# A hybrid decoder layer: another sequence of units, other PSUM banks for sums and values, and regrouped norms and first loads

### What is the reference?

```python
z = x @ W_in                       # x: 2048 x 1024 on each core
b_gate, c_gate, u, q, k, v, qi, ki, wi, gates = split(z)
y_a = b_gate * causal_depthwise_conv3(c_gate * u)
# indexer: each query keeps its 256 best keys
score = sum_h wi[t,h] * relu(qi[t,h] . LN(ki[s]))      # 8 heads of 64, causal
y_b = softmax attention of q over the kept keys         # 8 heads, 2 kv heads of 64
mix = sum_br sigmoid(gate_br) * (y_br @ P_br) @ W_o     # the sum over branches first
h = LayerNorm(alpha * x + mix)
out = LayerNorm(alpha * h + W_down relu(W_up h)^2)
```

### Which lines change?

The list puts attention block 3 with pair 2, block 1 with pair 4, block 0 and the projections of block 3 with pair 5, and those of block 2 with pair 7. `LEAD` moves kinds of units forward in rank (positive) or back (negative): projections q, k and v back by 600 places. Sums over heads use banks 4 to 6, values banks 5 to 7. The planner counts more bytes for `pre` and `gw`. In both norms one DVE instruction computes (x - mean) * gain before the root is known; the first norm then scales on ScalarE and adds the shift on GpSimd, the second scales and adds in two halves on DVE, each half stored by itself. The constants (SyncE) and index weights (GpSimd) are issued once two of the four first pieces of x have landed.

```diff
-        if p == 3:
-            units += attention_units(0) + proj_units(2)
-        if p == 5:
-            units += attention_units(1) + proj_units(3)
+        for name, m in WITH_PAIR.get(p, ()):
+            units += {"attention": attention_units, "projections": proj_units}[name](*m)
...
-        part("pool", 1.0, [("pool", ("bis", 3 + 3 * n // 10, 3 * n % 10))], lag=2.0, mb=0.5)
+        part("pool", 1.0, [("pool", ("bis", 3 + 3 * n // 10, 3 * n % 10))], lag=2.0, mb=0.68)
...
-        part("pool", 1.0, all_on("pe", gates_all(dcs=[dc - 3]) if dc > 2 else proj_all()), lag=2.0, mb=0.5)
+        part("pool", 1.0, all_on("pe", gates_all(dcs=[dc - 3]) if dc > 2 else proj_all()), lag=2.0, mb=0.68)
...
+WITH_PAIR = {2: (("attention", (3,)),), 4: (("attention", (1,)),), 5: (("attention", (0,)), ("projections", (3,))), 7: (("projections", (2,)),)}
+AFTER_PAIRS = (("attention", (2,)), ("gates", ()), ("convolution", ()))
+LEAD = {"sc": 5, "pv": -40, "ixa": -10, "rl": -10, "ixb": -10, "q": -600, "k": -600, "v": -600, "qi": -150, "ki": 300, "kn": 300, "kit": 300, "pp": -20, "wo": -40, "lh": 5, "ln": 5, "nb": 5, "hT": 5, "pre": 20, "gw": 600, "up": -5}
-BANKS = {"sc": (0, 1, 2, 3), "ixl": (0, 1, 2, 3), "acc": (4, 5, 6, 7), "sacc": (4, 5, 6, 7)}
+BANKS = {"sc": (0, 1, 2, 3), "ixl": (0, 1, 2, 3), "acc": (5, 6, 7), "sacc": (4, 5, 6)}
...
-                rank[x.engine, u] = n - (10000 if u[0] in URGENT else 0)
+                rank[x.engine, u] = n - (10000 if u[0] in URGENT else LEAD.get(u[0], 0))
...
-            nc.scalar.activation(out=k.nn[t % 3], in_=k.xr[t % 3], func=AF.Identity, bias=mv[:, 4:5], scale=mv[:, 2:3]).then_inc(*done.on(u))
+            nc.scalar.activation(out=k.nn[t % 3], in_=k.nn[t % 3], func=AF.Identity, scale=k.mv[t % 2][:, 2:3]).then_inc(*done.on(u))
...
+            nc.vector.scalar_tensor_tensor(out=k.nn[tt % 3], in0=k.xr[tt % 3], scalar=k.mv[tt % 2][:, 0:1], in1=k.lng, op0=ALU.subtract,
+                                           op1=ALU.mult).then_inc(*done.on(("og", tt)))
...
-            nc.vector.tensor_tensor(out=ot, in0=ot, in1=k.lng, op=ALU.mult).then_inc(*done.on(("og", t)))
-            v.wait_ge(*done.now())
-            nc.vector.tensor_tensor(out=ot, in0=ot, in1=k.lnb, op=ALU.add).then_inc(*done.on(("ob", t)))
+            for half in range(2):
+                part = ot[:, half * 512:(half + 1) * 512]
+                nc.vector.scalar_tensor_tensor(out=part, in0=part, scalar=mv[:, 2:3], in1=k.lnb[:, half * 512:(half + 1) * 512], op0=ALU.mult,
+                                               op1=ALU.add).then_inc(*done.on(("ob", t, half)))
...
         elif u == ("load", "w_qi"):
+            for piece in range(2):
+                p.wait_ge(*k.x_in[0][piece].at("in"))
...
         if kind == "const":
+            for piece in range(2):
+                sp.wait_ge(*k.x_in[0][piece].at("in"))
```

More of the change, by code:

```diff
@@ L300, in all_units @@
         units += index_units(p)
-        if p == 3:
-            units += attention_units(0) + proj_units(2)
-        if p == 5:
-            units += attention_units(1) + proj_units(3)
+        for name, m in WITH_PAIR.get(p, ()):
+            units += {"attention": attention_units, "projections": proj_units}[name](*m)
         units += bisect_units(p)
-    units += [("pre",) + x for x in PRE] + attention_units(2) + attention_units(3) + gate_units() + conv_units()
+    units += [("pre",) + x for x in PRE]
+    for name, m in AFTER_PAIRS:
+        units += {"attention": attention_units, "gates": gate_units, "convolution": conv_units}[name](*m)
     units += [("load", "w_p"), ("wdn", 0), ("wdn", 1), ("wdn", 2)] + [("wup", n) for n in range(4)]
@@ L506, in parts_of @@
     elif kind == "xr":
-        part("sp", 0.55, [("act", ("ln", u[1] - 3)), ("sp", ("load", "lnp1")), ("sp", ("gs", 7, 3))], lag=2.0, mb=0.5)
+        part("sp", 0.55, [("dve", ("wo", u[1] - 3)), ("sp", ("load", "lnp1")), ("sp", ("gs", 7, 3))], lag=2.0, mb=0.5)
     elif kind == "wo":
@@ L510, in parts_of @@
         part("pe", 16 * mm(512), [("sp", ("load", "w_o"))] + [("pool", ("pp", dc, t // 4)) for dc in range(NCH)], take=[u + (0,), u + (1,)])
-        part("dve", 2.8, [("pe", u), ("sp", ("xr", t)), ("act", ("ln", t - 2))], frees=[u + (0,), u + (1,)])
+        part("dve", 4.1, [("pe", u), ("sp", ("xr", t)), ("sp", ("load", "lnp1")), ("sp", ("lh", t - 3)), ("act", ("nb", t - 3)), ("act", ("ln", t - 2))] + all_on("dve", ym_all()), frees=[u + (0,), u + (1,)])
     elif kind == "ln":
[L513 to L516, removed]
+        part("pool", 1.15, [("dve", ("wo", u[1]))])
+        part("act", 1.16, [("pool", u), ("dve", ("wo", u[1]))])
     elif kind == "lh":
-        part("dve", 1.3, [("act", ("ln", u[1])), ("sp", ("load", "lnp1"))])
-        part("pool", 2.45, [("dve", u)])
+        part("pool", 2.45, [("act", ("ln", u[1]))])
         part("sp", 0.55, [("pool", u)], lag=2.0, mb=0.5)
@@ L541, in parts_of @@
         t = u[1]
-        part("sp", 0.55, [("act", ("l2", t - 3))] if t > 2 else [("sp", ("lh", t))] + all_on("act", [("ln", x) for x in range(NT)]), lag=2.0, mb=0.5)
+        part("sp", 0.55, [("dve", ("down", (t - 3) // 4, (t - 3) % 4))] if t > 2 else [("sp", ("lh", t))] + all_on("dve", [("wo", x) for x in range(NT)]), lag=2.0, mb=0.5)
     elif kind == "down":
@@ L545, in parts_of @@
         part("pe", 64 * mm(512), all_on("dve", [("up", g, f) for f in range(NF)]) + all_on("sp", [("wdn", q) for q in range(8)]), take=[u + (0,), u + (1,)])
-        part("dve", 2.8, [("pe", u), ("sp", ("hr", 4 * g + t)), ("act", ("l2", 4 * g + t - 2))], frees=[u + (0,), u + (1,)])
+        tt = 4 * g + t
+        part("dve", 4.1, [("pe", u), ("sp", ("hr", tt)), ("dve", ("l3", tt - 2)), ("sp", ("load", "lnp2"))] + ([("sp", ("l3", tt - 3))] if tt > 2 else [("sp", ("lh", x)) for x in range(NT - 3, NT)] + [("act", ("nb", x)) for x in range(NT - 3, NT)]), frees=[u + (0,), u + (1,)])
     elif kind == "l2":
@@ L549, in parts_of @@
         part("pool", 1.15, [("dve", ("down", t // 4, t % 4))])
-        part("dve", 0.28, [("pool", u)])
-        part("act", 1.16, [("dve", u)] + ([("sp", ("l3", t - 3))] if t > 2 else [("sp", ("lh", x)) for x in range(NT - 3, NT)] + [("act", ("nb", x)) for x in range(NT - 3, NT)]))
     elif kind == "l3":
-        part("dve", 2.45, [("act", ("l2", u[1])), ("sp", ("load", "lnp2"))])
+        part("dve", 1.3, [("pool", ("l2", u[1])), ("dve", ("down", u[1] // 4, u[1] % 4))])
         part("sp", 0.55, [("dve", u)], lag=2.0, mb=0.5)
@@ L1116, in act_program @@
             t = u[1]
[L1117 to L1121, removed]
-            nc.scalar.activation(out=k.nn[t % 3], in_=k.xr[t % 3], func=AF.Identity, bias=mv[:, 4:5], scale=mv[:, 2:3]).then_inc(*done.on(u))
+            act.wait_ge(*pool.at(("rstd1", t)))
+            act.wait_ge(*dve.at(("hg", t)))
+            nc.scalar.activation(out=k.nn[t % 3], in_=k.nn[t % 3], func=AF.Identity, scale=k.mv[t % 2][:, 2:3]).then_inc(*done.on(u))
         elif kind == "nb":
@@ L1142, in act_program @@
             ps.of(u).free(done, u)
[L1143 to L1153, removed]
 def dve_program(k, units):
@@ L1160, in dve_program, with stats @@
     done, pe, act, pool = k.dve_done, k.pe_done, k.act_done, k.pool_done
-    def stats(r, st, mv, name, t, before):
+    def stats(r, st, mv, name, t):
         for q in range(2):
@@ L1166, in stats @@
         v.wait_ge(*done.now())
-        v.wait_ge(*act.at(before))
+        if name == "1":
+            v.wait_ge(*act.at(("ln", t - 2)))
+        else:
+            v.wait_ge(*done.at(("ob", t - 2, 1)))
         nc.vector.bn_aggr(out=mv[:, 0:2], in_=st[:, 0:12]).then_inc(*done.on(("var" + name, t)))
[L1170 to L1173, removed]
     def residual(t, name, alpha, banks, loaded):
@@ L1406, in dve_program @@
             residual(t, "1", 2.0 * ALPHA, u, k.xr_in[t % 3].at(("in", t)))
[L1407 to L1412, removed]
-            v.wait_ge(*k.w_in_s["lnp1"].at("in"))
-            nc.vector.tensor_tensor(out=k.nn[t % 3], in0=k.nn[t % 3], in1=k.lng, op=ALU.mult).then_inc(*done.on(u))
+            stats(k.xr[t % 3], k.st[t % 2], k.mv[t % 2], "1", t)
+            v.wait_ge(*k.w_in_s["lnp1"].at("in"))
+            v.wait_ge(*k.h_out[t % 3].at(("out", t - 3)))
+            v.wait_ge(*act.at(("nb", t - 3)))
+            v.wait_ge(*done.all(ym_all()))
+            v.wait_ge(*done.now())
+            nc.vector.scalar_tensor_tensor(out=k.nn[t % 3], in0=k.xr[t % 3], scalar=k.mv[t % 2][:, 0:1], in1=k.lng, op0=ALU.subtract,
+                                           op1=ALU.mult).then_inc(*done.on(("hg", t)))
         elif kind == "hT":
@@ L1432, in dve_program @@
             residual(tt, "2", ALPHA, u, k.hr_in[tt % 3].at(("in", tt)))
-            stats(k.xr[tt % 3], k.st[tt % 2], k.mv[tt % 2], "2", tt, ("l2", tt - 2))
-        elif kind == "l2":
-            scaled_mean(k.mv[u[1] % 2], "2", u[1])
+            stats(k.xr[tt % 3], k.st[tt % 2], k.mv[tt % 2], "2", tt)
+            v.wait_ge(*k.w_in_s["lnp2"].at("in"))
```

(36 more changed lines are left out.)

### Where does the old version spend its time?

How to read it: one execution, slowest core, us unless ns; L and a number is a source line. 1 busy time by engine, 2 the same in 40 slices (tenths; PEclk the granted TensorE clock), 3 DMA queues, 4 the chain that set the end, 5 groups by cost and what they waited for, 6 DMA issues and landing times.

```text
span 1152.5 us, 20660 instructions; the slowest of 8 cores (1140.3 to 1152.5 us)
## 1 busy us (share of the span) xinstructions
PE 1047.7 (91%) x6655; PEld 466.8 (41%) x6773; DVE 661.9 (57%) x1211; ACT 536.0 (47%) x731; POOL 327.5 (28%) x798
## 2 busy tenths in 40 slices
PE   4998779588899789999988999999999999999996
PEld 2444333233434334433333444444444444444442
DVE  1267867578687898877959878523322332233233
ACT  1387868488598965767502336410330033013200
POOL 6056656465143540000336655100000000000000
PEclk9998889798999899999998999999999999999998
DMA  9722789979379824212486778822441244125011
GB/s 136 116 38 41 109 128 154 159 131 163 111 147 165 201 75 156 47 38 108 131 270 236 248 257 273 305 92 92 147 146 73 74 153 165 48 74 183 1 47 45
DMA packets 33497, 152.19 MB, mean 132 GB/s; under 512 B 5104, under 2 KB 5360, under 8 KB 27120
## 3 DMA queue, kind: packets, MB, share of 16 engines
q1 hardware_dynamic: 26496, 115.58, 29.3%
q0 software_dynamic: 6896, 35.28, 21.5%
HBM read 152.57 MB, written 54.53 MB: 180 GB/s over the span
## 4 chain that ended last, share of the span: by engine, by line
PE 77%; DMA 6%; DVE 5%; issue 5%; ACT 4%; POOL 2%; SPq 0%; DVEq 0%; ACTq 0%; POOLq 0%
PE psum L844 39%; PE psum L1012 19%; PE psum L950 5%; PE psum L986 4%; DMA g_scr<-sgs 3%; PE psum L934 3%; PE psum L897 3%; ACT ptile L1087 2%; PE psum L914 2%; DMA sgr<-g_scr 1%; DVE ptile L1329 1%; DMA xT<-x_t 1%; ACT rtmp L1055 1%; DVE sgr L1401 1%; DMA w_gs<-w_g 1%
## 5 line engine op out<-in xcount | busy, mean ns | idle before, releaser
L844 PE MATMUL psum<-mT,wup 128*128 128x512 bf16 x1002 | 222.0, 379 | 2.4 <-ACT mT L1132 1.2
L1012 PE MATMUL psum<-w_dn,upT 128*128 128x512 bf16 x1004 | 220.6, 379 | 1.1
L1087 ACT ACTIVATE ptile<-psum 128x1024 bf16<-128x1024 f32 (+3 forms) x160 | 135.7, 891 | 43.0 <-PE psum L934 42.7
L1012 PEld LDWEIGHTS psum<-w_dn,upT 128*128 128x128 bf16 x1024 | 100.2, 98 | 120.8
L1141 ACT ACTIVATE rt<-psum 128x512 bf16<-128x512 f32 x128 | 75.9, 596 | 156.3 <-PE psum L844 153.8
L844 PEld LDWEIGHTS psum<-mT,wup 128*128 128x128 bf16 x1024 | 99.7, 98 | 119.9 <-issue 1.7
L1456 POOL TENSOR_SCALAR mv<-mv 128x1 f32<-128x1 f32 (+1 forms) x36 | 12.6, 351 | 441.9 <-DVE mv L1168 418.5
L1428 DVE TENSOR_TENSOR upT<-rt 128x512 bf16<-128x512 bf16 x128 | 57.0, 449 | 129.7 <-ACT rt L1141 129.5
L844 PE MATMUL psum<-xT,w_gs 128*128 128x512 bf16 x485 | 120.7, 389 | 9.1 <-DMA w_gs<-w_g 3.2
L1307 DVE TENSOR_SCALAR_CACHE_REDUCE junk<-score,tk 128x512 bf16<-128x512 f32 (+6 forms) x70 | 107.7, 1538 | 35.5 <-POOL tk L1503 17.8
L1181 DVE SCALAR_TENSOR_TENSOR xr<-xr,psum 128x512 f32<-128x512 f32 x64 | 42.4, 682 | 119.1 <-PE psum L1012 115.3
(11 more groups left out here) (114 smaller groups left out, 1325.4 us busy)
## 6 DMA issues: line engine op xcount, KB each, us to landing
wup<-w_up_b SPq DMA_DIRECT2D x32, 1024.0 KB, 4.9
g_scr<-sgs SPq DMA_DIRECT2D x32, 512.0 KB, 9.7
sgr<-g_scr SPq DMA_DIRECT2D x32, 512.0 KB, 5.5
w_up_b<-w_up POOLq DMA_DIRECT2D x16, 512.0 KB, 10.9
w_dn_b<-w_down POOLq DMA_DIRECT2D x16, 512.0 KB, 9.1
w_dn<-w_dn_b SPq DMA_DIRECT2D x8, 1024.0 KB, 10.2
xr<-x SPq DMA_DIRECT2D x16, 512.0 KB, 5.6
h_scr<-nn SPq DMA_DIRECT2D x16, 512.0 KB, 5.6
```

The lines of the kernel that those rows point to most:

```text
L844: i = nc.tensor.matmul(p, w(c), x[:, c, :], start=(c == 0), stop=(c == n - 1))
L1012: i = nc.tensor.matmul(b.f32, k.upT[f][:, t * 128:(t + 1) * 128], k.w_dn[f // 4][:, f % 4, half * 512:(half + 1) * 512], start=(f == 0), s ...
L1087: nc.scalar.activation(out=k.ptile[:, a % RING, :, 0:n], in_=ps.both(u + (0,), n), func=AF.Exp, scale=0.125).then_inc(*done.on(("exp", m, ...
```

### How fast was the old version?

| | before |
|---|---|
| time, median of 3 | 1153.99 us (1153.54 to 1154.81) |
| profiled execution: time; span of the slowest core | 1153.53 us; 1152.5 us |
| spans of the 8 cores | 1140.3 to 1152.5 us |
| TensorE busy | 1047.7 us (91%) |
| VectorE (DVE) / ScalarE (ACT) / GpSimd (POOL) busy | 661.9 / 536.0 / 327.5 us |
| share of the chain that ended last: PE / DMA / DVE / ACT | 77 / 6 / 5 / 4% |
| of it the stores to the gate scratch, DMA g_scr<-sgs | 3% |

### Did it help?

The edit hardly moved the run time (-0.40%).

| | before | after |
|---|---|---|
| time, median of 5 | 1153.65 us | 1149.14 us |
| ratio, 95% interval | 1 | 0.9960 (0.9944 to 0.9976) |
| profiled execution: time; span of the slowest core | 1153.53 us; 1152.5 us (core 4) | 1148.36 us; 1146.9 us (core 5) |
| spans of the 8 cores | 1140.3 to 1152.5 us | 1121.9 to 1146.9 us |
| mean of the 8 spans | 1147.0 us | 1136.4 us |

The account below looks back on a forecast made before the run. TensorE, busy 91% of the span, was taken to bound the kernel, with gains in the gaps of the first 640 us and at both ends. 8 + 1.5 + 2.5 + 1 = 13 us of 1154 gave 1141 us, range 1127 to 1153.

Parts of the forecast that it names:

- The term for the start: First input: constants and first weights no longer share queues with its first half, cutting TensorE's 15.4 us wait by 1.5 us.
- filler: Query, key and value projections, held back by the planner to fill gaps in the first 640 us; no separate size.
- The rest of the sum: Everything but the start: 8 us from gaps before 640 us, 2.5 at the kernel's end, 1 in the first norm.
- Middle: Gaps of the first 640 us: most of TensorE's 12.0 us wait behind a gate eviction goes; 8 us net, clock included.
- The mechanism for the middle: Gate stretch: gate weights wait for all projections, so gates start later and their stores meet another stretch; 8 us net.
- The end: After the aggregation: passes shrink from 5.40 to about 2.7 us and the last store is half as large; 2.5 us gained.
- The norms' terms: Both norms lose a DVE pass: 2.5 us at the kernel's end, 1 us in the first norm.
- The first norm's 1 us: First norm: one pass fewer, gaining 1 us where TensorE waits for it.
- The strongest way to slower: Attention values: three banks stop two head groups overlapping; sixteen division waits at 1.5 us, 24 against 13, ending at 1165 us.

### Why the forecast had the direction right and the size wrong

**Main cause.** The gain came out as 4.5 us instead of 13 because the new start, in which the constants and the index weights wait for the first half of x, costs where it was expected to give. With both waits taken out again, the same kernel reached 0.9905 of the kernel before (0.9879 to 0.9931) against 0.9960 (0.9944 to 0.9976) with them: 6.3 us, with 3.5 either way. A gain of 1.5 us that became a loss of 6.3 makes 7.8 of the 8.5 us that are missing. Adding the constants' wait alone to the kernel before made it 1.46% (1.18 to 1.74%), 16.9 us, slower.

**The term for the start failed.** The step was that constants and first weights no longer share the queues with the first half of x, for 1.5 us. The input did arrive earlier, by 1.3 us in TensorE's wait (14.1 against 15.4). But the step followed only TensorE's first wait and not what the moved loads release. All constants share one count, VectorE's first unit waits for the whole count, and the last constant landed at 28.1 us instead of about 16.3 (slowest core of each kernel). That last load is 6 KB; it took 12.25 us beside the bulk loads of the index weights, the query weights and the rest of x, hardly more than the 11.7 us before, and was issued 11.2 us later. The Trainium skill says, in "DMA: Bandwidth & Descriptors", section "Issuing engines are not separate DMA queues", that DMAs from the sync and the GpSimd engine run on the same 16 DMA engines and interleave. The trace agrees: with the index weights not held back, and the constants late, the same 6 KB took 15.7 to 17.7 us over the cores, against 12.2 to 14.3 with them held.

Before, the constants came in at about 16.3 us, hardly a microsecond after the input (15.4): there was no slack to move them into. TensorE then waited 9.5 to 14.2 us on the eight cores for the normalised keys, against 0.5 us on the slowest core before. After that wait (9.5 us on the slowest core) it ran at a granted clock of 0.50, the lower of its two levels (1.2 instead of 2.4 GHz), from 36.2 to 40 us, and was back at 1.00 by 44 us. The first gate product came 13.2 us later in the mean of the cores (168.9 against 155.7), 7.2 of which went away with the old start. The other 6.0 stay with the old start too, so they belong to the new sequence. With the old start TensorE waits a second time for x, 3.4 to 5.2 us over the cores: the query, key and value projections that filled that time in the kernel before now come later. The forecast held them back as filler and had no price for this. Of the two waits the constants' is the culprit: with the index weights issued at once and the constants late, the kernel was at 0.9989 (0.9958 to 1.0020). The opposite run, constants at once and index weights held, gave 0.9953 (0.9903 to 1.0003), which can't be told from the changed kernel's. The evidence for that half is its two executions without a lowered clock, 1141.8 us against 1148.3 to 1150.8, and the earlier first gate product (163.1 us).

**The rest of the sum had the right size.** Middle, end and first norm were put at 8 + 2.5 + 1 = 11.5 us. With the old start the change gave 0.95%, 11.0 us (8.0 to 14.0). That the middle's share fits is luck, since its mechanism failed.

**The mechanism for the middle was wrong.** The step was that gates start later, their stores meet another stretch, and the 12.0 us wait behind the gate eviction goes. The wait in that place did shrink to 3.0 us, and with an eighth of the stores' bytes the 3.0 us are still there, so they are not the stores'. But the store behind the wait hadn't moved away: it took 38.8 us to land, where it had taken 36.9, and a second one took 24.4. The first gate product moved by only 13 us, and the weight conversions still run beside it (the last is issued at 415.4 us, before at 409.8); that they are what slows the stores is likely, but no run separates it.

ScalarE, which evicts gates, index scores and attention scores in a fixed order, waited for gate stores four times, 21.3 us in all, where it had waited once, 14.4 us; in the mean of the eight cores 18.1 instead of 11.5 us. TensorE's wait turned up behind other evictions: 8.7 us for an index score, after ScalarE's 11.0 us for the second long store, and 4.2 for an attention score, after 4.7 us for another store.

So the stretch from the first gate product to the first convolution gained nothing: it grew from 237.4 to 257.2 us in the mean of the cores, and TensorE's idle time in it from 27.9 to 33.9 us (here and below the mean of the six cores whose gate products are all recorded). The gain came from further on. Attention left over in the merge stretch, 27.4 us of TensorE's records on the slowest core, had been done earlier. Idle time fell from 3.5 to 0.0 us in the convolutions, from 9.8 to 3.1 in the merge stretch and from 13.5 to 8.0 behind it. With the start's 7.6 us more, all gaps together shrank by only 2.1 us, of the 8.9 that these cores gained; the other 6.8 are shorter busy time, at a mean granted clock of 0.979 instead of 0.974. What raised the clock wasn't isolated.

**The stores also decide which core is last.** The mean of the cores fell by 10.6 us, the slowest by 5.6, since the same program now ended between 1121.9 and 1146.9 us. With an eighth of the gate stores' bytes, in the changed kernel with its late start, the cores ended between 1123.1 and 1128.7 us and the ratio was 0.9794 (0.9778 to 0.9810). The trace says the same: in the changed kernel ScalarE waited for gate stores from 9.6 us on the core that ended first to 21.3 to 25.0 on the four that ended last, and not at all with the thin stores. That run takes 14.7 MB of writes out and reads another tensor in the merge, so about 19 us is a bound on what the stores cost in the changed kernel; whether they cost less in the kernel before wasn't tried. This cost is no part of the 6.3 us at the start: the wait for the keys stayed at 10.5 us and more with the thin stores.

**The end came out as forecast, 2.5 us, with two parts otherwise.** The passes after the aggregation shrank by 1.96 us and not 2.7, because GpSimd's root took 1.32 us beside VectorE's pass where it had taken 0.57 alone, and the next pass waited for it. The store of half the size made up the difference, 2.28 us from the last pass to the end of the span instead of 2.83. The Trainium skill, in "SBUF — State Buffer", section "SBUF: two separate sides", describes a port pair that either GpSimd or VectorE locks for a whole instruction, also when VectorE has two SBUF inputs and GpSimd reads SBUF. The trace agrees in part: the root, begun 0.41 us into the pass, ended 0.42 us after it, but the one-column addition before the root, begun 0.04 us into the same pass, took its usual 0.22 us.

**The norms' terms came out about right.** End and first norm were put at 3.5 us together. With the norms alone in the kernel before, the ratio was 1.0024 (0.9976 to 1.0071), which can't separate 3.5 us from nothing. But its four executions without a lowered clock took 1149.4 to 1150.2 us, against 1151.5 to 1155.1 in eleven of the kernel before, 3.5 us less by the medians. The first norm's 1 us by itself wasn't measured.

**The strongest way to slower didn't come about.** It was that three banks for values make sixteen groups of heads wait for their division, at an estimated 1.5 us each, which it drew from no row, 24 us. TensorE's list of waits after the change has no entry of that kind above 1 us.

### What carries over to other kernels?

Before delaying a load to clear the way for another, look up who waits for it and when it lands now: small constants that come in a microsecond after the critical input have no slack, and a 6 KB load took 11.7 to 17.7 us here beside bulk loads. A wait that disappears from one place in an in-order schedule can come back in another as long as the transfer behind it is no shorter; look at the landing time of the transfer, not at the name of the wait. Where eight cores run the same program and the slowest one counts, read the spans of all cores: here a better mean with twice the spread gave half the gain.

### What did the hardware show beyond that?

Identical programs on eight cores ended 19.2 to 25.0 us apart in four executions of the changed kernel, and 5.6 to 9.3 us apart in three once an eighth of the gate stores' bytes was left. The longest gate store took 25.1 to 39.5 us to land, core by core, and 10.6 to 13.0 with the thin stores: waiting for the stores, not the work, spread most of the cores' ends. GpSimd's one-column power took 0.57 us alone and 1.32 us beside a VectorE pass over 1024 columns with two tensor inputs; its median over the 36 in the kernel rose from 0.568 to 1.317 us.
